# Four projections of an RWKV-7 time mixing from f32 matmuls to three fp32r products of split parts, with the residual in device memory meanwhile

### What does this kernel compute?

```python
xx = xprev - x
xr, xw, xk, xv, xa, xg = (x + xx * mix[m] for m in range(6))
r = xr @ wr                                   # the four 1024 x 1024 projections: r, k, v and wo
w_log = -jax.nn.softplus(-(w0 + jnp.tanh(xw @ w1) @ w2)) - 0.5
k = xk @ wk
v = xv @ wv
a = jax.nn.sigmoid(a0 + (xa @ a1) @ a2)
g = jax.nn.sigmoid(xg @ g1) @ g2
kk = heads(k * k_k)
kk = kk / jnp.maximum(jnp.sqrt(jnp.sum(kk * kk, axis=-1, keepdims=True)), 1e-12)
k = k * (1 + (a - 1) * k_a)
decay = jnp.exp(-jnp.exp(heads(w_log)))
y, s_new = _wkv7_scan(s0, rh, decay, kh, vh, -kk, kk * heads(a))
...
out = ((y + bonus).astype(x.dtype) * g) @ wo
# outside: x = x + rmsnorm(out)
```

### Which lines change?

The inputs and weights of k, r, v and wo are split into high and low parts, and each tile is 48 fp32r matmuls in place of 16 f32 ones. ScalarE rounds the weights (`p_hi`) and the inputs (`input_high`), GpSimd takes the weights' remainders (`p_lo`), VectorE the inputs' (`input_low`, `yg_low`). The parts lie where the feed-forward's parts will lie later and, for the weights' high parts, in new space; so the first weights of the low-rank products and some scratch move into `x`, whose content is written to device memory after the input's transposes and read back once the preparation is done. The first three tiles (not four) of k, and now also of v, go in turn over `kt`.

```diff
+        x = sb("x", [P, KT, T])
+        ring_hi = rounded("ring_hi", [P, RING, KT, P])
...
+        ring_lo = rounded("ring_lo", [P, RING, KT, P])
...
-        lo1 = arena[:, A_R:A_R + KT * 288].rearrange("p (k n) -> p k n", n=288)
+        x_flat = x[:].rearrange("p k t -> p (k t)")
+        lo1 = x_flat[:, 0:KT * 288].rearrange("p (k n) -> p k n", n=288)
...
+        in_hi = hidsplit[0]
+        in_lo = {"k": hsplit[1], "r": hsplit[1], "v": hsplit[0], "wo": hidsplit[1]}
+        squares = x
...
-        rinv = [h[:, k + 2, :] if k + 2 < KT else tmp[:, k + 2 - KT, :] for k in range(KT)]
+        rinv = [x[:, k, :] for k in range(KT)]
...
@@ sync (transfers)
+            eng.wait_ge(sm["tile_read"], TB["xin"] + 10)
+            load(a_x, x[:], sm["x_out"])
+            eng.wait_ge(sm["x_out"], 16)
             for name, o, m in (("rwkv_w1", 0, LW), ("rwkv_a1", LW, LA), ("rwkv_g1", LW + LA, LG)):
...
+            eng.wait_ge(sm["unit_done"], KT)
+            load(x[:], a_x, sm["x_in"])
...
@@ tensor
+            PASSES = ((0, 0), (0, 1), (1, 0))
+            def in_parts(name, j, kt):
+                w = WB[name] + j
+                s = tset(WTILE[w])
+                lhs, rhs = (ring_hi[:, w % RING, kt, :], ring_lo[:, w % RING, kt, :]), (in_hi[:, kt, :], in_lo[name][:, kt, :])
+                for n, (u, v) in enumerate(PASSES):
+                    for z in range(2):
+                        ins = pe.matmul(ps[:, s + 512 * z:s + 512 * z + HALF], lhs[u], rhs[v][:, HALF * z:HALF * z + HALF],
+                                        start=kt == 0 and n == 0, stop=kt == KT - 1 and n == len(PASSES) - 1)
+                return ins
+            def first_tiles(name, at):
+                begin(WTILE[WB[name] + LOOK - 1])
+                pe.wait_ge(sm["pw_lo"], WB[name] + LOOK)
+                for kt in range(KT):
+                    pe.wait_ge(sm["in_lo"], at + kt + 1)
+                    for j in range(LOOK):
+                        ins = in_parts(name, j, kt)
+                        if kt == KT - 1:
+                            ins.then_inc(sm["tile_full"], 1)
+            def in_tile(name, j):
+                begin(WTILE[WB[name] + j])
+                pe.wait_ge(sm["pw_lo"], WB[name] + j + 1)
+                for kt in range(KT):
+                    ins = in_parts(name, j, kt)
+                ins.then_inc(sm["tile_full"], 1)
...
-            gemm("k", bufA, None, first=RING)
+            first_tiles("k", 0)
+            for j in range(LOOK, KT):
+                in_tile("k", j)
...
-            gemm("r", bufA, (sm["xm_ready"], 4 * KT))
-            gemm("v", bufB, (sm["xm_ready"], 5 * KT))
+            pe.wait_ge(sm["in_lo"], 2 * KT)
+            for j in range(KT):
+                in_tile("r", j)
+                if j + 2 < KT:
+                    lo2_pair(j + 2)
+            first_tiles("v", 2 * KT)
+            for j in range(LOOK, KT):
+                if j == 3:
+                    head_sums(TB["kks"], squares, (sm["prep_sq"], 0))
+                if j == 5:
...
+                in_tile("v", j)
...
-            gemm("wo", yg, None)
+            pe.wait_ge(sm["yg_lo"], KT + 1)
+            for j in range(KT):
+                in_tile("wo", j)
...
@@ scalar
+            def p_hi(w):
+                act.wait_ge(w_in[w % RING], 16 * (w // RING + 1))
+                if w >= RING:
+                    act.wait_ge(sm["tile_full"], WTILE[w - RING] + 1)
+                f(ring_hi[:, w % RING], ring[:, w % RING], ACT.Copy).then_inc(sm["pw_hi"], 1)
+            def input_high(src, m, kt):
+                act.wait_ge(sm["xm_ready"], m * KT + kt + 1)
+                f(in_hi[:, kt, :], src[:, kt, :], ACT.Copy).then_inc(sm["in_hi"], 1)
...
             for n in range(KT):
+                if n == KT - 1:
+                    take(RTILES[n])
+                    input_high(h, 5, 0)
+                    input_high(h, 5, 1)
                 wide_copies(rb[:, n, :], RTILES[n])
+                if n < KT - 1:
+                    p_hi(WB["r"] + n + LOOK)
+                else:
+                    for kt in range(2, KT):
+                        input_high(h, 5, kt)
                 if n + 2 < KT:
                     loras(n + 2)
                 if n:
                     decays(n - 1)
+                if n == KT - 2:
+                    p_hi(WB["v"] + LOOK - 1)
...
@@ vector
+            def input_low(name, src, at, kt):
+                dve.wait_ge(sm["in_hi"], at + kt + 1)
+                v.tensor_tensor(in_lo[name][:, kt, :], src[:, kt, :], in_hi[:, kt, :].bitcast(F32), ALU.subtract).then_inc(sm["in_lo"], 1)
...
             for kt in range(KT):
                 if kt + 1 < KT:
                     sums(kt + 1)
+                if kt == KT - 2:
+                    for i in range(KT):
+                        input_low("v", h, 2 * KT, i)
                 scale(kt)
...
@@ gpsimd
+            def p_lo(w):
+                pool.wait_ge(sm["pw_hi"], w + 1)
+                p.tensor_tensor(ring_lo[:, w % RING], ring[:, w % RING], ring_hi[:, w % RING].bitcast(F32), ALU.subtract).then_inc(sm["pw_lo"], 1)
...
+            for w in range(WB["wo"]):
+                p_lo(w)
...
```

More of the change, by code:

```diff
@@ L220, in sem @@
             return ctx.enter_context(nc.semaphore(name))
-        x = sb("x", [P, KT, T])
         con = sb("con", [P, NCONST])
@@ L230, in build @@
         scrap = sb("scrap", [P, 12])
+        x = sb("x", [P, KT, T])
+        ring_hi = rounded("ring_hi", [P, RING, KT, P])
         with nc.sbuf_tensor("arena", [P, A_RING + RING * KT * P], F32) as arena:
             pass
-        hsplit = rounded("hsplit", [P, 2, KT, T])
-        hidsplit = rounded("hidsplit", [P, 2, KT, T])
+        hsplit = [rounded(f"hsplit{u}", [P, KT, T]) for u in range(2)]
+        hidsplit = [rounded(f"hidsplit{u}", [P, KT, T]) for u in range(2)]
         wsplit = rounded("wsplit", [P, 4, 2, KT, P])
+        sb("between", [P, A_RING - A_WSPLIT - 8 * KT * P])
+        ring_lo = rounded("ring_lo", [P, RING, KT, P])
         ring = arena[:, A_RING:A_RING + RING * KT * P].rearrange("p (s k n) -> p s k n", s=RING, n=P)
@@ L245, in build @@
         kkb, vb, yb = xx, bufA, sg
-        lo1 = arena[:, A_R:A_R + KT * 288].rearrange("p (k n) -> p k n", n=288)
+        x_flat = x[:].rearrange("p k t -> p (k t)")
+        lo1 = x_flat[:, 0:KT * 288].rearrange("p (k n) -> p k n", n=288)
         hwa = ost[:, 256:256 + T]
-        lo2 = arena[:, A_R + 6 * T:A_R + 6 * T + D]
-        mixed = [bufA, bufB, region(A_SG), region(A_AG)]
+        lo2 = x_flat[:, 6 * T:6 * T + D]
+        mixed = [bufA, region(A_R), region(A_SG), region(A_AG)]
+        in_hi = hidsplit[0]
+        in_lo = {"k": hsplit[1], "r": hsplit[1], "v": hsplit[0], "wo": hidsplit[1]}
+        squares = x
         ssq = tmp[:, 3, 0:8]
@@ L299, in build @@
         kn = ost[0:NH, 256:256 + T]
-        sel = arena[0:NH, A_H:A_H + D]
-        rinv = [h[:, k + 2, :] if k + 2 < KT else tmp[:, k + 2 - KT, :] for k in range(KT)]
+        sel = tmp[0:NH].rearrange("p a b -> p (a b)")[:, 0:D]
+        rinv = [x[:, k, :] for k in range(KT)]
         yg = yb
@@ L319, in build @@
                  "snat_ready", "state_out", "glu_ready", "conv_done", "dec_mul", "dec_sum", "dec_done", "dw_parts", "dw_moved",
-                 "diag_ready", "ln_v", "out_scaled", "y_done", "dec_scaled", "vm_ready", "sig_ready", "hist_copied"]
+                 "diag_ready", "ln_v", "out_scaled", "y_done", "dec_scaled", "vm_ready", "sig_ready", "hist_copied",
+                 "x_out", "x_in", "pw_hi", "pw_lo", "in_hi", "in_lo", "yg_hi", "yg_lo"]
         sm = {n: sem(n) for n in NAMES}
@@ L333, in build @@
         CV = {n: sem(f"{n}c") for n in ("w_hi", "w_lo", "h_hi", "h_lo", "z_hi", "z_lo")}
+        a_x = a["x_spill"].rearrange("p (k t) -> p k t", t=T)
         block = ctx.enter_context(nc.Block())
@@ L583, in gemm @@
                         terms.append((ring[:, w % RING, kt, :], src[:, kt, :], p))
[L584 to L592, removed]
                     product(WTILE[w], terms)
-                    if name == "r" and j + 2 < KT:
-                        lo2_pair(j + 2)
             def head_sums(t, src, pre):
@@ L665, in _ @@
             lo2_pair(1)
-            gemm("r", bufA, (sm["xm_ready"], 4 * KT))
-            gemm("v", bufB, (sm["xm_ready"], 5 * KT))
+            pe.wait_ge(sm["in_lo"], 2 * KT)
[8 more added lines that the diff above has]
+                if j == 5:
+                    pe.wait_ge(sm["kn_ready"], 1)
+                    pe.wait_ge(sm["sel_ready"], 1)
+                    for k in range(KT):
+                        product(TB["kk"] + k, [(sel[:, P * k:P * k + P], kn, [])])
+                in_tile("v", j)
             def pairs(g):
@@ L884, in _ @@
             state_turns("fst0")
-            PASSES = ((0, 0), (0, 1), (1, 0))
             def parts(t, lhs, rhs, i, k, slot=None):
@@ L892, in parts @@
                     for z in range(2):
```

(78 more changed lines are left out.)

### Where does the old version spend its time?

One profiled execution on the slowest core, in us unless ns is written; L12 is line 12 of the kernel. 1 busy time (PEld: TensorE's weight loads), 2 busy tenths in 40 slices (PEclk: granted clock), 3 DMA queues, 4 the chain that ended last, 5 costly groups with the idle time before them and its releaser, 6 DMA issues.

```text
span 1904.5 us, 43786 instructions
## 1 busy us (share of the span) xinstructions
PE 1792.8 (94%) x18715; PEld 1611.1 (85%) x18715; DVE 1147.1 (60%) x1909; ACT 526.9 (28%) x898; POOL 557.6 (29%) x527
## 2 busy tenths in 40 slices
PE   6999998999998989999999998999797999999998
PEld 5767777889888669989999996775597989999998
DVE  6148323564654218884848555999508884857735
ACT  2026221222223223322222223102444222222213
POOL 0000000121123125445444445002044454444433
PEclk8999989999998999999999999999898999999999
DMA  5211200000000521213232222313011223223222
GB/s 162 78 34 55 70 0 2 15 15 4 15 15 3 123 78 45 77 58 109 74 98 77 84 76 59 84 51 93 6 52 46 76 64 103 72 86 87 63 87 76
DMA packets 228798, 117.72 MB, mean 62 GB/s; under 512 B 26321, under 2 KB 226473, under 8 KB 228489
## 3 DMA queue, kind: packets, MB, share of 16 engines
q1 hardware_dynamic: 227243, 114.85, 21.3%
q10 hardware_dynamic: 1390, 0.44, 0.1%
HBM read 109.31 MB, written 6.67 MB: 61 GB/s over the span
## 4 chain that ended last, share of the span: by engine, by line
PE 76%; DVE 13%; issue 7%; ACT 2%; DVEq 1%; DMA 1%; SPq 0%; ACTq 0%; POOL 0%
PE ps L893 35%; PE ps L546 21%; PE ps L682 12%; PE ps L623 3%; PE ps L1050 2%; DVE arena L1940 1%; DVE arena L1756 1%; DVE x L1561 1%; DVE tmp L1535 1%; DVE arena L1944 1%; DVE arena L1758 1%; PE ps L1060 1%; DVE hsplit L1565 1%; DVE arena L1923 1%; DVE arena L1949 1%
## 5 line engine op out<-in xcount | busy, mean ns | idle before, releaser
L893 PE MATMUL ps<-hsplit,wsplit 128*128 128x288 f32 x4608 | 627.4, 299 | 36.6 <-DVE hsplit L1565 21.7
L893 PEld LDWEIGHTS ps<-hsplit,wsplit 128*128 128x128 f32 x4608 | 623.3, 192 | 39.8 <-issue 25.1
L2118 POOL TENSOR_TENSOR wsplit<-arena,wsplit 128x1024 fp32r<-128x1024 f32 (+2 forms) x152 | 324.1, 2137 | 302.1 <-ACT wsplit L1336 301.6
L546 PE MATMUL ps<-arena 128*128 128x288 f32 (+1 forms) x1376 | 338.6, 408 | 2.0 <-DMA arena<-rwkv_wk 1.3
L546 PEld LDWEIGHTS ps<-arena 128*128 128x128 f32 (+1 forms) x1376 | 258.7, 189 | 81.1 <-ACT arena L1174 4.0
L893 PE MATMUL ps<-hidsplit,wsplit 128*128 128x288 f32 x2112 | 285.9, 297 | 9.2 <-DVE arena L1925 4.9
L893 PEld LDWEIGHTS ps<-hidsplit,wsplit 128*128 128x128 f32 x2112 | 282.7, 190 | 10.4 <-DVE arena L1925 5.4
L682 PE MATMUL ps<-arena 64*64 64x64 f32 (+2 forms) x7008 | 267.8, 230 | 22.5 <-DVE arena L1756 13.1
L682 PEld LDWEIGHTS ps<-arena 64*64 64x64 f32 x7008 | 239.7, 138 | 42.4 <-DVE arena L1756 18.2
L1336 ACT ACTIVATE wsplit<-arena 128x1024 fp32r<-128x1024 f32 (+2 forms) x152 | 141.7, 942 | 273.0 <-PE ps L893 190.5
L1943 DVE SCALAR_TENSOR_TENSOR arena<-arena,par 128x512 f32<-128x512 f32 x176 | 168.8, 959 | 23.3 <-DVE arena L1940 6.2
(11 more groups left out here) (225 smaller groups left out, 1753.3 us busy)
## 6 DMA issues: line engine op xcount, KB each, us to landing
arena<-ffn_w_in SPq DMA_DIRECT2D x88, 512.0 KB, 3.9
arena<-ffn_w_out SPq DMA_DIRECT2D x48, 384.0 KB, 3.3
arena<-conv_w_in SPq DMA_DIRECT2D x16, 512.0 KB, 4.0
arena<-rwkv_wk SPq DMA_DIRECT2D x8, 512.0 KB, 8.1
arena<-rwkv_wr SPq DMA_DIRECT2D x8, 512.0 KB, 4.0
arena<-rwkv_wv SPq DMA_DIRECT2D x8, 512.0 KB, 4.1
arena<-rwkv_wo SPq DMA_DIRECT2D x8, 512.0 KB, 4.4
arena<-ffn_w_out SPq DMA_DIRECT2D x16, 256.0 KB, 2.7
```

The costliest lines, as they stand in the source:

```text
L546: ins = pe.matmul(ps[0:m, o:o + HALF], lhs, rhs[:, HALF * z:HALF * z + HALF], start=st, stop=sp)
L893: ins = pe.matmul(ps[:, s + 512 * z:s + 512 * z + HALF], lhs(u, i), rhs[:, v, j, HALF * z:HALF * z + HALF], start=i == 0 and n == 0, stop= ...
L2118: p.tensor_tensor(wsplit[:, at % 4, 1, 0:nf], ring[:, at % 2, 0:nf], wsplit[:, at % 4, 0, 0:nf].bitcast(F32), ALU.subtract)\
```

### How fast was the old version?

| what | value |
|---|---|
| median of 3 runs | 1911.11 us (1911.1 to 1912.81) |
| span of the profiled execution | 1904.5 us (the page gives no other time of it) |
| PE busy | 1792.8 us (94%) |
| DVE, ACT, POOL busy | 1147.1 us (60%), 526.9 us (28%), 557.6 us (29%) |
| chain that ended last, PE share | 76%: 35% in line 893 (split products), 21% in line 546 (`product`) |
| first four k tiles, in turn over `kt` (line 623) | 29.91 to 59.86 us |
| v, with r's last two tiles, head sums, kk and g (line 546) | 176.28 to 295.46 us |
| wo (line 546) | 640.58 to 702.94 us |

### Faster or slower?

Run time stayed within half a per cent, up by 0.26%.

The kernel after took 1918.18 us (median of six runs) against 1911.34 us before, 6.8 us or 0.36% more; the ratio on record, of fast executions alone (one of the kernel before took 7182.29 us), is 1.0026, with a 95% interval of 1.0014 to 1.0038. It is slightly slower by either. The profiled execution has a span of 1917.5 us at a mean granted clock of 0.959.

A forecast was written before the change was run, and what follows sets the result against it. TensorE was taken to set the end, through its matmuls from 64 us to v's end. Gains of 12 (k), 1 (r), 8 (v) and 10 (wo) make 31 us, less 4 for the clock: 27, so 1884 us, range 1867 to 1898.

The forecast's parts named there:

- k, predicted 12 us gained: k projection: three tiles paced by VectorE, five at 6.1 us, the 4.05 us weight wait hidden behind the fourth; about 12 us gained.
- r and the wait before v: r projection and the wait ahead of v: VectorE 7.7 us a tile, ScalarE 8.1 with weight rounding; only about 1 us gained.
- the low parts wait behind the preparation: Ahead of v: its eight low parts stand behind most of VectorE's chain, so r with this wait gains about 1 us.
- v to the recurrence: v projection: 14 us less matmul, offset by stops before its first and for head sums and a slower clock; 8 us net.
- The tile of 6.1 us: Projection tile in split form: 48 matmuls at 126 ns, 6.1 us against 7.8 in f32; up to 55 us over 32 tiles.
- wo, predicted 10 us gained: wo projection: 14 us gained by the split, less about 4 for splitting its input last; 10 us.
- The way to the other side: Stops in r and v drop the clock through v and products behind it, costing 40 us: about 1924 us; chance of slower 0.07.
- The residual's trip through device memory: The residual's way through device memory was said to lie off the path; no size given.

### Why was the prediction wrong?

The prediction was 1884 us, faster by 27; measured were 1918.18 us, slower by 7. The main cause is GpSimd, which the prediction's sum does not contain. The change gives it a subtraction of two SBUF operands for each of the 32 weight tiles of the four projections k, r, v and wo. In k's first tiles and in r's later ones it does this beside a VectorE that is nearly always busy, and the two engines shut each other out. With the subtractions left out (the output then lacks a term) the kernel took 1888.08 us, 30 us less than with them and inside the range forecast, 1867 to 1898 us.

- *k, predicted 12 us gained with the wait for the fifth tile's weights hidden behind the fourth tile: measured 4.7 us lost.* The step that failed is that nothing but the transfer stood in the way of these weights. Their remainder took GpSimd 12.88 us, since VectorE ran 24 mixes (the inputs of the later low-rank products) in a row and kept GpSimd out, and TensorE stood for 10.3 us. Holding the mixes back until k's weights were split ended k 10.7 us sooner and took the kernel to 1904.87 us. The first k product, too, came 5.3 us later than before the change, and 1.3 with no subtractions. With none k ran without a gap and gained 12.0 us (it ended at 83.34 us in place of 95.34): the predicted term.
- *r and the wait before v, predicted about 1 us gained, with VectorE at 7.7 us of work for each tile it prepares: measured 10.4 us lost.* The step that failed is that this work was taken as constant. From 152 to 201 us each tile's preparation met a subtraction, in which one VectorE instruction took 2.5 to 3.0 us in place of 0.5 to 0.75, and came to 9.7 to 10.0 us. TensorE ended r at 185.6 us and stood 21.3 us for v's low parts, which are queued behind that chain. Without the subtractions v started at 179.74 us, 12.2 us sooner than before the change: k's 12.0 and 0.2 of r's. That the low parts wait behind the preparation was foreseen; it still makes a wait of 10.8 us without GpSimd's work. With v alone put back to f32 TensorE did not stand there at all, and the kernel took 1904.61 us.
- *v to the recurrence, predicted 8 us gained (14 of matmul less 6 for stops and the clock): from v's start to the recurrence 104.3 us before, 95.7 after, 8.6 gained.* The size was right, in part by luck. v's own tiles gained 7.3, not 14: a tile took 6.4 us at the full clock, not 6.1, and the first three and the last three ran in part at the lower clock, 21.8 us each in place of 19.2. TensorE did not stand for the head sums, and the products for the norms of kk came out 1.3 us shorter.
- *The tile of 6.1 us.* It was worked out from 103 matmuls that fell in 13 us, 126 ns each. The row lies in the stretch of the kernel before where 576 matmuls took 75.04 us, 130 ns each; elsewhere 576 took 76.96 us, 134 ns each, and 48 of those are 6.4 us.
- *wo, predicted 10 us gained (14 less 4 for the split of its input): nothing gained.* The 14 were 8.6, for the tile of 6.4 us and because the first ones ran at a lower clock. The 4 were 8.3: the stretch from the first transpose of the updated state to wo's first product grew from 16.5 to 24.8 us. The low parts stand in VectorE's program in the middle of the state update; VectorE stood there 2.60 us for ScalarE's rounding, and TensorE behind it 3.14 us at once; GpSimd's subtractions lengthen three of the low parts. Without the subtractions the stretch was still 23.0 us, so most of the 8.3 is the split on ScalarE and VectorE; what the input's and what the weights' rounding costs was not told apart. With wo alone put back to f32 the stretch was 16.4 us and the time was the same, 1918.42 us.
- *The way to the other side, stops of TensorE that drop the clock through all of v and behind it, 40 us lost:* it did not happen at that size. TensorE ran at 2.4 GHz until r ended (granted clock 1.00); from 180 to 220 us, around the stop, the mean was 0.71 and 0.69, between its two levels of 2.4 and 1.2 GHz, and from 220 to 240 us 1.00 again. It fell a second time around the products for the norms of kk (0.84 from 240 to 260 us, 0.82 from 260 to 280), where it had fallen before the change too: the 0.66 that the prediction took for the mark of a stop lies around them, and TensorE was busy for all 20.00 us there. The two falls cost v's tiles some 2.6 us each.
- *The residual's trip through device memory, said to lie off the path:* it did. Neither of its transfers stands in the chain of waits up to wo's end, nor do the engines wait for one.

The Trainium skill, page SBUF — State Buffer, section "Who interferes with whom", says that a VectorE instruction with two SBUF inputs contends with a GpSimd instruction that reads SBUF; the rules at the end of the page add that the second to issue waits until the first is done. The trace agrees on the instructions with two SBUF inputs that took 2.8 to 3.0 us in r. It differs in k: there GpSimd waited 10.5 us (12.88 less 2.4), not for one mix of about 0.75 us, and the measurement decides. The same wait was 12.3 us long in all with wo in f32 and 12.0 with v in f32.

Left open: the recurrence itself, from its start to the state's first transpose, took 327.9 us before and 330.4 after, 330.2 with no subtractions. That was not followed. What decides which of the two engines is let in stays open too.

### What carries over to other kernels?

Before work is moved to an idle GpSimd, look at what VectorE does in that stage: if it streams instructions over SBUF operands, price each GpSimd pass as lost VectorE time, here some 2 us for a weight tile, or as a wait until VectorE pauses. Where the order is free, hold VectorE's long run back until GpSimd is done: one wait of that kind was worth 13.3 us here. An engine's busy share is no constant of a stage; ask which engines share something with it. A faster product is worth only as much as its operands are early: v lost ahead of its first matmul more than its split products saved, wo about as much.

### What did the runs show of the hardware?

- A GpSimd subtraction of 128x1024 values took 2.4 us alone. Met by VectorE work, either it held up one VectorE instruction (with two SBUF inputs 0.75 us became 2.8 to 3.0 us, a `TENSOR_SCALAR` of 0.52 us became 2.45 us) or it waited itself, 12.88 us beside a run of 24 mixes. Both were seen against the same mixes: the subtraction at 51.00 us took 2.75 us and lengthened the mixes, the one at 59.73 us waited to their end, and with the mixes held back one at 77.10 us took 2.74 us. What decides which engine is let in was not settled.
- Even a VectorE copy of 128x8 values took 2.31 us at the end of such a run, ending with the subtraction that had waited (0.16 us with no subtractions).
- After a stop of TensorE the granted clock was lower: the PE timeline has the first pairs of fp32r matmuls of v's and k's first tiles at 0.68 us and later ones at 0.43 us. It was lower, too, behind products that left no gap, those for the norms of kk (16 input rows, from 249.61 us): v's next tile started with pairs of 0.68 us, up to 266.5 us.
- At the full clock three fp32r products of split parts took 6.4 us for a tile of 48 matmuls, its 16 f32 matmuls 7.8 us: about 133 ns against 489 ns a matmul of 128x128 by 288 columns.
